# Seven half-size products in place of eight in the feed-forward of blocks 1 to 3 of a two-layer hybrid decoder trunk, with part of the operand sums on GpSimd

## The diff under test

In layer passes 2 to 7 both feed-forward products are done with seven products of half-size blocks instead of eight (Winograd's form of Strassen's scheme), in two halves `h` of 2048 hidden channels. The two halves of the positions, the two halves of the contracted channels and pairs of output chunks form the 2 x 2 blocks. `first` makes a 128x128 block product of four matmuls for each of eight quadruples `k`, in groups of four, and `second` the way back. The weight combinations are made once, in passes 0 and 1: GpSimd forms four sums per fill, and all seven operands go to an internal DRAM tensor, from which later passes load them in bf16 through SyncE's queue. Of the four sums of H chunks, kinds 1 and 2 are made on VectorE and kinds 3 and 4 on GpSimd (`h_sum` in both programs). W has six slots instead of eight, several tiles share memory (FR, TH, S, NT), and the norms, stores and loads around a block change places accordingly. The plain `ff1` and `ff2` stay in passes 0 and 1.

```diff
-NSLOT = 8
+NSLOT = 6
...
+FIRST1 = (2, 1, 5, 3, 6, 7, 4)
+ORDER1 = (2, 1, 5, 6, 3, 7, 4)
+ORDER2 = (1, 6, 7, 2, 4, 5, 3)
...
-        out += [("wi", i, cg) for cg in (2, 3, 1, 0)]
-        out += [("tap", i, gi) for gi in range(4)]
-        out += [("wo", i, og) for og in range(2)]
-        for q in range(4):
-            out += [("w1", i, q, hg) for hg in range(2)]
-            out += [("w2", i, q, og) for og in range(2)]
+        out += [("wi", i, 2), ("wi", i, 3), ("tap", i, 0), ("tap", i, 1), ("wi", i, 1), ("wi", i, 0),
+                ("tap", i, 2), ("tap", i, 3), ("wo", i, 0), ("wo", i, 1)]
+        if i < NL:
+            for q in range(4):
+                out += [("w1", i, q, hg) for hg in range(2)]
+                out += [("w2", i, q, og) for og in range(2)]
+        else:
+            out += [("combined", i, n) for n in range(32)]
...
+        def combined(i, duo, c, j, group):
+            n, at_el = divmod(duo * DUO + c * 256, FILL)
+            f = ("combined", i, n)
+            wait_weights(f, 0, group)
+            return W[:, SLOT[f], at_el + j * 128:at_el + (j + 1) * 128]
...
+        def first(i, h, k, p):
+            group = ("first", i, h, k, p)
+            b = k % 4 if p in (1, 6, 7, 4) else 4 + k % 4
+            if p == 1:
+                take_bank(b, ("first21", i, h, k))
+            elif p == 2:
+                take_bank(b, ("first11", i, h, k))
+            elif p == 5:
+                take_bank(b, ("first12", i, h, k))
+            elif p == 6:
+                pe.wait_ge(*at("p1", i, h, k))
+            elif p == 3:
+                pe.wait_ge(*at("p5", i, h, k))
+            elif p == 7:
+                pe.wait_ge(*at("u2", i, h, k))
+            else:
+                pe.wait_ge(*at("t22", i, h, k))
+            for c in range(4):
+                if p in (1, 2):
+                    dc = c if p == 1 else 4 + c
+                    pe.wait_ge(*at("h", "2", i, 0, dc))
+                    rhs = H[:, dc, tsl(0)]
+                elif p == 3:
+                    pe.wait_ge(*at("h", "2", i, 1, 4 + c))
+                    rhs = H[:, 4 + c, tsl(1)]
+                else:
+                    n = {5: 1, 6: 2, 7: 3, 4: 4}[p]
+                    pe.wait_ge(*at("h_sum" if n < 3 else "h_late", i, n, c))
+                    rhs = HT[n][:, c, :]
+                ins = nc.tensor.matmul(bank(b), lhsT=combined(i, duo1(h, k // 2, p), c, k % 2, group), rhs=rhs,
+                                       start=c == 0 and p in (1, 2, 5), stop=c == 3, skip_group_check=True)
+            ins.then_inc(*up("mm", group))
...
+        def second(i, h, q, p, kk):
+            group = ("second", i, h, q, p)
+            b = q if p in (1, 6, 7, 4) else 4 + q
+            if kk == 0:
+                if p in (1, 2, 5):
+                    take_bank(b, ("second", i, h, q, {1: 4, 2: 2, 5: 3}[p]))
+                else:
+                    pe.wait_ge(*at("x2", i, h, q, {6: 1, 7: 6, 4: 7, 3: 5}[p]))
+            for c in range(4):
+                kp = 4 * kk + c
+                if p in (1, 2, 3):
+                    name = {1: "11", 2: "21", 3: "22"}[p]
+                    pe.wait_ge(*at("f" + name, i, h, kp))
+                    rhs = FQ[name][:, kp, :]
+                else:
+                    n = {5: 1, 6: 2, 7: 3, 4: 4}[p]
+                    pe.wait_ge(*at("f_sum", i, h, n, kp))
+                    rhs = FT[n][:, kp, :]
+                ins = nc.tensor.matmul(bank(b), lhsT=combined(i, duo2(h, kk, q // 2, p), c, q % 2, group), rhs=rhs,
+                                       start=kp == 0 and p in (1, 2, 5), stop=kp == 7, skip_group_check=True)
+            if kk == 1:
+                ins.then_inc(*up("mm", group))
...
+            norm_sum("2", i, 1, 7)
+            for h in range(2):
+                for g in range(2):
+                    for p in order1(h, g):
+                        for k in range(4 * g, 4 * g + 4):
+                            first(i, h, k, p)
+                for p in ORDER2:
+                    for kk in range(2):
+                        for q in range(4):
+                            second(i, h, q, p, kk)
+                        if h == 1 and kk == 0 and p == 5:
+                            norm_sum("f" if last else "1", nb if last else i + 1, 0, 0)
+                        if more and h == 1 and kk == 0 and p == 3:
+                            norm_sum("1", i + 1, 1, 1)
+                    if more and h == 1 and p == 7:
+                        norm_sum("1", i + 1, 0, 7)
...
+            if i < NL:
+                plain_products(i)
+            else:
+                combined_products(i)
...
+        def h_sum(i, n, c):
+            out = HT[n][:, c, :]
+            if n == 1:
+                dve.wait_ge(*at("h", "2", i, 1, c))
+                a, b = H[:, c, tsl(1)], H[:, c, tsl(0)]
+            else:
+                dve.wait_ge(*at("h", "2", i, 1, 4 + c))
+                dve.wait_ge(*at("h_sum", i, 1, c))
+                a, b = H[:, 4 + c, tsl(1)], HT[1][:, c, :]
+            nc.vector.tensor_tensor(out=out, in0=a, in1=b, op=ALU.subtract).then_inc(*up("h_sum", i, n, c))
+        def f_sum(i, h, n, kp):
+            if n == 3:
+                dve.wait_ge(*at("f22", i, h, kp))
+                dve.wait_ge(*at("f12", i, h, kp))
+                a, b = FQ["22"], FQ["12"]
+            elif n == 1:
+                dve.wait_ge(*at("f_sum", i, h, 3, kp))
+                dve.wait_ge(*at("f11", i, h, kp))
+                a, b = FQ["12"], FQ["11"]
+            elif n == 2:
+                dve.wait_ge(*at("f_sum", i, h, 1, kp))
+                a, b = FQ["22"], FT[1]
+            else:
+                dve.wait_ge(*at("f_sum", i, h, 2, kp))
+                dve.wait_ge(*at("f21", i, h, kp))
+                a, b = FQ["21"], FT[2]
+            nc.vector.tensor_tensor(out=FT[n][:, kp, :], in0=a[:, kp, :], in1=b[:, kp, :],
+                                    op=ALU.subtract).then_inc(*up("f_sum", i, h, n, kp))
+        def add11(i, h, k):
+            s = S[:, k % 4, :]
+            dve.wait_ge(*at("p1", i, h, k))
+            dve.wait_ge(*at("mm", ("first", i, h, k, 2)))
+            nc.vector.tensor_tensor(out=s, in0=bank(4 + k % 4), in1=s, op=ALU.add).then_inc(*up("t11", i, h, k))
...
+        def out11(i, h, k):
+            s = S[:, k % 4, :]
+            dve.wait_ge(*at("t11", i, h, k))
+            nc.vector.scalar_tensor_tensor(out=FQ["11"][:, k, :], in0=s, scalar=0.0, in1=s, op0=ALU.max,
+                                           op1=ALU.mult).then_inc(*up("f11", i, h, k))
...
+        def out21(i, h, k):
+            dve.wait_ge(*at("r21", i, h, k))
+            nc.vector.tensor_tensor(out=FQ["21"][:, k, :], in0=bank(k % 4), in1=S[:, k % 4, :],
+                                    op=ALU.mult).then_inc(*up("f21", i, h, k))
...
+        def add2(i, h, q, p):
+            dc = quad_columns(q)[1 if p in (7, 4, 5) else 0]
+            tt = 0 if p in (1, 2, 4) else 1
+            b = q if p in (1, 6, 7, 4) else 4 + q
+            dve.wait_ge(*at("mm", ("second", i, h, q, p)))
+            if p in (2, 5, 3):
+                dve.wait_ge(*at("x2", i, h, q, {2: 1, 5: 7, 3: 6}[p]))
+            xap = X[:, dc, tsl(tt)]
+            nc.vector.tensor_tensor(out=xap, in0=bank(b), in1=xap, op=ALU.add).then_inc(*up("x2", i, h, q, p))
...
+            for h in range(2):
+                if h == 0:
+                    for c in range(4):
+                        h_out("2", i, 1, c)
+                    for c in range(4):
+                        h_sum(i, 1, c)
+                for k in range(4):
+                    add11(i, h, k)
+                if h == 0:
+                    for c in range(4, 8):
+                        h_out("2", i, 1, c)
+                    for c in range(4):
+                        h_sum(i, 2, c)
+                for k in range(4):
+                    out11(i, h, k)
+                for k in range(4):
+                    add12(i, h, k)
+                for k in range(4):
+                    add22(i, h, k)
+                for k in range(4):
+                    out21(i, h, k)
+                for n in (3, 1):
+                    for kp in range(4):
+                        f_sum(i, h, n, kp)
+                for k in range(4, 8):
+                    add11(i, h, k)
+                for k in range(4, 8):
+                    out11(i, h, k)
+                for n in (2, 4):
+                    for kp in range(4):
+                        f_sum(i, h, n, kp)
+                for k in range(4, 8):
+                    add12(i, h, k)
+                for k in range(4, 8):
+                    add22(i, h, k)
+                for k in range(4, 8):
+                    out21(i, h, k)
+                for n in (3, 1, 2):
+                    for kp in range(4, 8):
+                        f_sum(i, h, n, kp)
+                for q in range(4):
+                    add2(i, h, q, 1)
+                for kp in range(4, 8):
```

(207 more changed lines are left out.)

426 lines of the change are left out of this document (245 added, 181 removed).

## The computation

```python
def reference(x, norm1_g, w_in, ..., w_ff1, w_ff2, final_g):
    for l in range(DEPTH):
        h = rms_norm(x, norm1_g[l])
        proj = jnp.einsum('bsd,dc->bsc', h, w_in[l])
        ...
        mix = jnp.concatenate([a_out, b_out], axis=-1)
        x = x + jnp.einsum('bsc,cd->bsd', mix, w_out[l])
        h = rms_norm(x, norm2_g[l])
        f = jnp.square(jax.nn.relu(jnp.einsum('bsd,df->bsf', h, w_ff1[l])))
        x = x + jnp.einsum('bsf,fd->bsd', f, w_ff2[l])
    return rms_norm(x, final_g)
```

## Baseline

| | |
|---|---|
| median of the runs | 2961.78 us |
| the profiled execution | 2959.37 us, span 2958.3 us |
| granted TensorE clock of that core | 0.969 of full speed |
| TensorE matmuls busy | 2731.5 us (92%) |
| VectorE busy | 1475.7 us (50%) |
| ScalarE busy | 894.0 us (30%) |
| GpSimd busy | 162.2 us (5%) |
| share of TensorE in the chain that ended last | 79% |

### One profiled run, no edit

The page is one execution under the profiler, slowest core; times in us unless marked ns, Lnnn a source line. Parts: engine busy times, 40 slices in busy tenths (PEclk is TensorE's granted clock), DMA queues, the critical chain, the costliest instruction groups (busy, mean ns, idle before and its releaser), DMA issues.

```text
span 2958.3 us, 37365 instructions; the slowest of 8 cores (2936.3 to 2958.3 us)
## 1 busy us (share of the span) xinstructions
PE 2731.5 (92%) x13156; PEld 1288.6 (44%) x13156; DVE 1475.7 (50%) x2156; ACT 894.0 (30%) x1441; POOL 162.2 (5%) x193
## 2 busy tenths in 40 slices
PE   5799997899979999899978999989998899998998
PEld 1444444344444444444435444444444444453443
DVE  3753456543745435553555534554454644555444
ACT  2431134312443113431234222252232521234113
POOL 1010000100000000000000000000000000000000
PEclk9899999999989999999999999999999999999999
DMA  8685606945468451675466653476456755238521
GB/s 141 140 123 76 86 2 145 154 72 86 145 147 127 69 83 64 119 131 86 82 185 124 97 84 58 113 115 115 73 118 180 121 79 86 65 87 135 81 34 57
DMA packets 277298, 301.94 MB, mean 102 GB/s; under 512 B 18816, under 2 KB 246272, under 8 KB 272896
## 3 DMA queue, kind: packets, MB, share of 16 engines
q0 software_dynamic: 189280, 184.56, 42.8%
q1 hardware_dynamic: 87840, 114.99, 12.9%
HBM read 442.12 MB, written 41.94 MB: 164 GB/s over the span
## 4 chain that ended last, share of the span: by engine, by line
PE 79%; DVE 7%; DMA 6%; ACT 3%; issue 3%; SPq 2%; ACTq 0%; DVEq 0%; POOL 0%; POOLq 0%
PE ps L274 79%; DVE H L710 2%; DMA GP<-spd 2%; DMA MIX<-gad 2%; DMA W<-w_in 2%; DVE F L827 1%; DVE W L740 1%; DMA spd<-MIX 1%; DVE MIX L722 1%; SPq L1011 1%; SPq L1048 1%; DVE SQ L797 1%; DMA gad<-GP 0%; ACT U L516 0%; ACT GP L589 0%
## 5 line engine op out<-in xcount | busy, mean ns | idle before, releaser
L274 PE MATMUL ps<-H,W 128*128 128x512 bf16 x5632 | 1260.6, 384 | 40.5 <-DVE H L710 35.3
L274 PE MATMUL ps<-F,W 128*128 128x512 bf16 x4096 | 893.1, 379 | 4.8 <-DVE F L827 4.8
L274 PEld LDWEIGHTS ps<-H,W 128*128 128x128 bf16 x5632 | 555.1, 99 | 726.8 <-issue 84.4
L814 DVE TENSOR_TENSOR X<-ps,X 128x512 f32<-128x512 f32 x640 | 439.9, 693 | 596.8 <-PE ps L274 596.8
L274 PEld LDWEIGHTS ps<-F,W 128*128 128x128 bf16 x4096 | 399.7, 98 | 490.7 <-issue 10.9
L597 ACT ACTIVATE SIG<-ps 128x512 f32<-128x512 f32 x256 | 152.8, 597 | 851.4 <-PE ps L274 849.4
L827 DVE TENSOR_TENSOR F<-ps,SIG 128x512 bf16<-128x512 f32 x256 | 177.3, 693 | 251.0 <-ACT SIG L597 250.6
L827 DVE TENSOR_TENSOR F<-ps,RT 128x512 bf16<-128x512 f32 x256 | 177.4, 693 | 218.2 <-ACT RT L597 218.2
L274 PE MATMUL ps<-MIX,W 128*128 128x512 bf16 x1024 | 243.3, 401 | 41.2 <-DVE SQ L797 35.3
L597 ACT ACTIVATE RT<-ps 128x512 f32<-128x512 f32 x256 | 152.9, 597 | 282.1 <-PE ps L274 267.5
L710 DVE SCALAR_TENSOR_TENSOR H<-X,PV,NSD 128x512 bf16<-128x512 f32 x208 | 194.3, 976 | 46.6 <-ACT NSD L532 46.6
(11 more groups left out here) (81 smaller groups left out, 1131.7 us busy)
## 6 DMA issues: line engine op xcount, KB each, us to landing
W<-w_ff POOLq DMA_DIRECT2D x128, 1024.0 KB, 11.4
W<-w_in POOLq DMA_DIRECT2D x30, 1024.0 KB, 8.8
W<-tapd SPq DMA_DIRECT2D x24, 1024.0 KB, 5.2
X<-xT SPq DMA_DIRECT2D x64, 256.0 KB, 7.2
W<-w_out POOLq DMA_DIRECT2D x16, 1024.0 KB, 18.0
outT<-X SPq DMA_DIRECT2D x16, 1024.0 KB, 4.7
MIX<-xT SPq DMA_DIRECT2D x48, 256.0 KB, 4.8
spd<-MIX SPq DMA_DIRECT2D x32, 256.0 KB, 7.3
```

The costliest lines, as they stand in the source:

```text
L274: return nc.tensor.matmul(out, lhsT=lhsT, rhs=rhs, start=first, stop=last)
L814: nc.vector.tensor_tensor(out=xap, in0=bank(bank_of[group]), in1=xap, op=ALU.add).then_inc(*up("x", i, name, dc, tt))
```

## A guess before measuring

TensorE was taken to set the pace in the feed-forward. From 2962 us, 163 us of matmuls came off and waits of 18, 27, 18, 12 and 35 us were added, giving 2909; for overlap it said 2895 us, range 2830 to 2975.

## Timing with the edit

New time over old: 0.965, so faster.

The changed kernel takes 0.965 of the time before (95% interval 0.959 to 0.971), at 2849.59 us, with 2846.14, 2859.73 and 2871.74 us in three further runs; in a second set of runs beside the experiments the ratio is 0.962 (0.960 to 0.965), at 2849.96 and 2850.61 us.

What follows compares the result with a forecast made beforehand.

Steps and rivals of the forecast that it cites:

- The forecast had 163 us: Feed-forward of six of the eight layer passes: 896 matmuls replace 1024, 0.212 us each, taking 163 us off.
- 110 us of such costs: New waits across the kernel, set against the saved matmuls: 18, 27, 18, 12 and 35 us before overlap.
- cost nothing: Feed-forward: the H chunk sums on GpSimd have some 30 us there, so they were put at no cost.
- Waits inside the new feed-forward: 45 us forecast: Feed-forward of passes 2 to 7: 27 us at the start and 18 us where the first products end.
- 27 us on the H chunks at the start: Start of the feed-forward: H chunks at 0.98 us each stand before the sums, 4 to 5 us x 6.
- 18 us on a queue in the middle of each half: Where first products end: twelve subtractions and a PSUM add precede the next accumulation, 1 to 2 us for 12 halves.
- estimated at 0.45 us: VectorE in the feed-forward: the dense bf16 subtraction was taken at 0.45 us, where the strided one takes 0.69 us.
- From layer 0 to layer 1: 18 us forecast: Layer passage: eight H chunks now come behind the last adds, 6 us x 3, 18 us.
- 12 for the taps in all passes: Convolution taps reload later than before: 12 us lost.
- The writing of the combinations in block 0: 35 us forecast: Block 0: each layer writes 29 MB beside 17 MB of weights, DMA engines nearly full, 35 us lost over both layers.

## Review

### Why the forecast held, and where its sum was off

The forecast was 2895 us (2830 to 2975), faster by over 2% at 0.55; measured were 2846 to 2872 us, 2850 in the middle. The main cause was named rightly: in the feed-forward TensorE sets the pace, so 768 fewer matmuls shorten the kernel. Issuing as many matmuls again, with all else of the change kept, brought it to 3006 to 3013 us, 157 us more, at 27.2 us per stage. The forecast had 163 us.

The kernel gained 104 to 111 us (ratios of 0.965 and 0.962 to 2962 us), and with the matmuls put back it was 1.6% slower than before (ratio 1.016, 1.0135 to 1.0184): all else that the change does costs about 47 us together. The forecast had 110 us of such costs, 96 after some overlap, which is twice as much. By stage the costs are 83 us, and against them stands a gain of 35 us that was not forecast. One cost was put at nothing and others were too large, so that 2850 us lies well inside the range is in part luck. By stage, averaged over six cores (116 us less in all):

- **That the sums on GpSimd "cost nothing" was wrong.** The forecast looked at whether GpSimd had time for the sums of the H chunks, not at what its work does to VectorE. While its eight sums run (11.4 us), four VectorE subtractions take 5.25 us instead of 1.43, four norm chunks 4.52 instead of 2.73, and four outputs 4.40 instead of 2.50. With the sums back on VectorE the kernel took 2819 to 2822 us, 28 to 31 us less; with the sums on VectorE and GpSimd repeating them for nobody it took 2859 to 2868 us. This is a part of the change that its title names, and it loses: eight dense sums take VectorE 2.9 us (2 x 1.43), and with them on GpSimd its other passes take 7.5 us longer (14.17 against 6.66). The Trainium skill states the cause on the page SBUF — State Buffer, section "Who interferes with whom": a VectorE instruction with two SBUF inputs contends with a GpSimd instruction that reads SBUF. The traces agree: the three slowed kinds all take two SBUF inputs. VectorE's passes with one PSUM input were not slowed: in passes 0 and 1, where GpSimd sums weights, the 53 products with a PSUM bank that ran wholly beside such a sum took 0.692 us in the median, as did the 59 that ran beside none (core 7).
- **Waits inside the new feed-forward: 45 us forecast, 30 measured, with another cause.** The stages are 133 us shorter in all where the matmuls alone are worth 27.2 x 6 = 163 us. The forecast put 27 us on the H chunks at the start and 18 us on a queue in the middle of each half. On core 7 TensorE waited 25.0 us in the first products and 4.9 us in the second ones, but the 27 us came near by luck: with the sums on VectorE, and the same H chunks ahead of them, it waited 1.7 us in the first products. In the whole stage of pass 2 its waits then were 1.2 us, against 5.4 before that, and the stage took 199.2 us against 226.8 before the change: nearly all of the loss was GpSimd's. The dense bf16 subtraction, estimated at 0.45 us, took 0.42.
- **A gain that was not in the sum: 35 us.** In passes 2, 4 and 6 the mixer stage is 11 to 13 us shorter. The change also moves the store of the last block and the loads of X behind the convolution's spread on SyncE's queue, and a wait of 13.7 us goes. In the kernel before, that move alone gave a ratio of 0.990 (0.987 to 0.993) and these stages at the same length (123.4 to 123.7 us). So three tenths of the gain (35 of 116 us) have nothing to do with seven products. Undoing the move in the changed kernel was not tried.
- **From layer 0 to layer 1: 18 us forecast, and 12 for the taps in all passes; 41.5 us measured.** The forecast saw that eight norm chunks come behind the last adds, and priced the wait alone. In pass 3 TensorE waits 9.5 us for them in steps (3.2 before the change), and the granted clock goes to 0.51, so that the matmuls behind run slower too. With the chunks ahead of the last adds the wait was 4.8 us, the three stages 7 to 8.5 us shorter and the kernel 2825 to 2829 us. About 19 us of the 41.5 are left then. The waits for the reloaded taps were about as forecast, 13.1 us in all on core 7.
- **The writing of the combinations in block 0: 35 us forecast, 11 measured.** The engines' load was foreseen (0.94 of all 16 in the feed-forward of pass 1), but no wait followed from it: TensorE waited 2.7 us in that stage (1.4 before the change). A share near one was taken for a stall, and it was none. The wait that grew is in the feed-forward of pass 0, from 1.8 to 5.9 us, and most of that is for the H chunks: five of them ran beside GpSimd's sums of weights and took 2.0 to 2.6 us each, where two together took 1.41 us before. By the trace this is GpSimd's work again and not the DMA engines'; no run tried it alone.

The sum as measured on the mean core: -163 + 30 (waits in the stage) + 42 (layer passage and taps) + 11 (block 0) - 35 (the place of the store and the loads) = -115 us.

### What to carry to other kernels

Before work is moved from VectorE to GpSimd, look at what VectorE does in the same microseconds: if those passes take both inputs from SBUF, the price is their slowing, and the moved work has to be dearer than that. Where such a change also moves queue entries, time that part alone in the kernel before; otherwise its gain is put down to the idea. A row of short waits on TensorE is to be priced with the matmuls behind it, since the granted clock can go down over it.

### What the runs showed of the hardware that was not expected

- VectorE and GpSimd took turns. In the feed-forward of pass 2 (core 7) VectorE starts its four kind 2 sums at 930.22, 931.51, 932.81 and 934.10 us, and GpSimd starts sums of its own at 929.71, 931.27, 932.56 and 933.86 us: one of each, every 1.30 us. Alone, VectorE starts such a sum every 0.34 us (930.95, 931.29, 931.63 with the late sums on it), and GpSimd's sums of twice the width take 2.13 to 2.15 us in block 0, about 1.07 for this width by an estimate from it. 0.34 + 1.07 = 1.41 is near the 1.30 measured, so it looks as if each waits for the other's whole instruction. The Trainium skill says so on the page SBUF — State Buffer, section "SBUF: two separate sides"; the lock itself was not tried further.
- At the start of the mixer stage of pass 3, single matmuls with gaps of 0.55 to 1.4 us between them were followed by a granted clock of 0.51 (1124 to 1129 us), the level of 1.2 GHz; once the matmuls came without gaps again it was back at 1.00 (1131 to 1137 us). Over the whole stage the mean was 0.91, with the chunks ahead 0.95. TensorE's busy time for the same work was 118.25 us against 113.98.
